# Norm rows multiplied out of a stationary root, and a final scaling on three engines

## What was changed

`row_of` no longer multiplies ones with a diagonal: the inverse root itself, read with a stride of zero, is the stationary operand, the identity is the moving one, and each half of the tokens has a matmul of its own. VectorE's diagonal goes. One `keep_clock` before the means goes ahead of ff1, and one goes between the means of the last norm. In gated attention a token panel is split by token tiles around the scores, `moba_normalise(2)` moves behind the gated product, and the wait for the values' copy moves behind two out2 panels. In the last norm ScalarE multiplies by the gain ahead of the row, VectorE then multiplies seven tiles by the row in two instructions, GpSimd multiplies the eighth by a copy of the row, and three stores take the place of four.

```diff
...
@@ -362,10 +362,10 @@
                     else:
                         free(rg, s)
                         sp.dma_start(raw[:, s, :], panels[(down + 3 * j) * SLOTS + N_MOD_FIRST + unit]).then_inc(landed[s], 16)
-            for q in range(4):
-                sp.wait_ge(S["fin_ok"], q + 1)
-                sp.dma_start(out[:, 2 * q:2 * q + 2, :], tmp_a[:, 2 * q:2 * q + 2, :]).then_inc(S["stored"], 16)
-            sp.wait_ge(S["stored"], 4 * 16)
+            for done, n, ks in (("fin_ok", 1, slice(0, 4)), ("fin_pool", 1, slice(7, 8)), ("fin_ok", 2, slice(4, 7))):
+                sp.wait_ge(S[done], n)
+                sp.dma_start(out[:, ks, :], tmp_a[:, ks, :]).then_inc(S["stored"], 16)
+            sp.wait_ge(S["stored"], 3 * 16)
 
         def need(eng, s, value):
 
@@ -462,6 +462,9 @@
             sum_squares(3)
 
             sum_squares(4)
+            pool.wait_ge(S["rr_ok"], 4)
+            nc.gpsimd.tensor_tensor(out=tmp_a[:, KT - 1], in0=tmp_a[:, KT - 1], in1=rr_sb[:], op=ALU.mult
+                                    ).then_inc(S["fin_pool"], 1)
 
 
         @block.scalar
...
@@ -934,13 +937,22 @@
                     last_tap(c, fconv_acc, fconv_w, fconv_b, S["ftap_act"])
                 split_hi(up + c + 1, SLOTS - 1)
 
+            def final_scaled(k):
+                nc.scalar.activation(tmp_a[:, k], xres[:, k], ACT.Copy, scale=col("final_g", k))
+
             for j in range(2):
                 for g in range(1 - j, 3 - j):
                     split_all(GROUP["down"] + 3 * j + g + 1)
                 if j == 1:
                     root_table()
-                squares(range(4 * j, 4 * j + 4), RES_DOWN)
+                for k in range(4 * j, 4 * j + 4):
+                    squares((k,), RES_DOWN)
+                    if k < KT - 1:
+                        final_scaled(k)
             root(4)
+            final_scaled(KT - 1)
+            act.wait_ge(S["rs_mm"], 6)
+            nc.scalar.copy(rr_sb[:], aux[:, 0, 0:T]).then_inc(S["rr_ok"], 1)
 
 
         @block.vector
@@ -992,13 +1004,7 @@
             def inverse(n, dst):
 
                 dve.wait_ge(S["rt_done"], n + 1)
-                step(nc.vector.reciprocal(dst, stat[:, 0]))
-
-            def broadcast(n, src, wait=True):
-
-                tt(out=diag[:], in0=spread(ident, 1, TT), in1=spread(src, 2, P), op=ALU.mult).then_inc(S["rs_done"], 1)
-                if wait:
-                    dve.wait_ge(S["rs_mm"], n)
+                return nc.vector.reciprocal(dst, stat[:, 0])
 
             rs_ps = aux[:, 3, 0:T]
 
...
@@ -1293,8 +1299,8 @@
             add_unit(0, (7,), 16, halves=1)
             split_lo(GROUP["ff1"], 1)
             dve.wait_ge(S["res_ok"], RES_OUT + KT)
-            inverse(1, stat[:, 1])
-            broadcast(1, stat[:, 1])
+            inverse(1, stat[:, 1]).then_inc(S["rs_done"], 1)
+            dve.wait_ge(S["rs_mm"], 1)
             norm_apply(1, lambda k: modc[:, 32 + k:33 + k], lambda k: modc[:, 24 + k:25 + k],
                        lambda k: split_lo(GROUP["ff1"], {3: 2, 7: 3}[k]) if k in (3, 7) else None)
 
@@ -1357,14 +1363,12 @@
             split_lo(i2, 3)
             dve.wait_ge(S["res_ok"], RES_FF2 + KT)
 
-            inverse(2, stat[:, 2])
+            step(inverse(2, stat[:, 2]))
             step(tt(out=stat[:, 3], in0=stat[:, 2], in1=aux[:, 2, TT:2 * TT], op=ALU.mult))
             tt(out=stat[:, 3], in0=stat[:, 3], in1=stat[:, 2], op=ALU.mult).then_inc(S["ratio_ok"], 1)
-            inverse(3, stat[:, 1])
-            step(tt(out=stat[:, 1], in0=stat[:, 1], in1=stat[:, 2], op=ALU.mult))
-            broadcast(2, stat[:, 1], wait=False)
+            step(inverse(3, stat[:, 1]))
+            tt(out=stat[:, 1], in0=stat[:, 1], in1=stat[:, 2], op=ALU.mult).then_inc(S["rs_done"], 2)
             dve.wait_ge(S["rr_ok"], 1)
-            broadcast(3, stat[:, 2], wait=False)
 
             def glr_scaled():
                 dve.wait_ge(S["glr_mm"], 1)
@@ -1515,12 +1519,12 @@
             tt(out=og2[:].rearrange("p h (t i) -> p (h t) i", t=TT), in0=spread(ident, 1, GLA_HEADS * TT),
                in1=spread(og_stat[:, 1], 2, P), op=ALU.mult).then_inc(S["og_diag"], 1)
             moba_max(2)
-            moba_normalise(2)
             dve.wait_ge(S["og_row"], 1)
             step(tt(out=og[:], in0=og[:], in1=proj_ps[:, 0].rearrange("p (n t) -> p n t", n=GLA_HEADS), op=ALU.mult))
             for h in range(GLA_HEADS):
                 last = stt(out=og[:, h], in0=og[:, h], scalar=col("gla_g", h), in1=gr_sb[:, h], op0=ALU.mult, op1=ALU.mult)
             last.then_inc(S["gla_f"], 1)
+            moba_normalise(2)
             split_lo(o2, 2)
             dve.wait_ge(S["gla_f"], 1)
             dve.wait_ge(S["gla_h"], 1)
@@ -1559,8 +1563,7 @@
             lo3((6, 7))
             split_lo(up, 3)
             dve.wait_ge(S["res_ok"], RES_OUT2 + KT)
-            inverse(4, stat[:, 1])
-            broadcast(4, stat[:, 1], wait=False)
+            inverse(4, stat[:, 1]).then_inc(S["rs_done"], 1)
             dve.wait_ge(S["rr_ok"], 3)
             norm_apply(3, lambda k: col("ffn_g", k), lambda k: zero8[:, k:k + 1],
                        lambda k: split_lo(up + 1, k // 2) if k % 2 else None, rs=rr_sb[:])
@@ -1623,12 +1626,10 @@
             add_unit(0, (7,))
             dve.wait_ge(S["res_ok"], RES_DOWN + KT)
 
-            inverse(5, stat[:, 1])
-            broadcast(5, stat[:, 1])
-            for k in range(KT):
-                last = stt(out=tmp_a[:, k], in0=xres[:, k], scalar=col("final_g", k), in1=rs_ps, op0=ALU.mult, op1=ALU.mult)
-                if k % 2:
-                    last.then_inc(S["fin_ok"], 1)
+            inverse(5, stat[:, 1]).then_inc(S["rs_done"], 1)
+            dve.wait_ge(S["rs_mm"], 5)
+            for ks in (slice(0, 4), slice(4, 7)):
+                tt(out=tmp_a[:, ks], in0=tmp_a[:, ks], in1=spread(rs_ps, 1, ks.stop - ks.start), op=ALU.mult).then_inc(S["fin_ok"], 1)
 
 
         @block.tensor
@@ -1727,10 +1728,10 @@
                         pe.wait_ge(x_ready[0], x_ready[1] + 2 * s + 2)
                     panel(g, s, par, act_hi, act_lo, 2 * s, s == 0, s == SLOTS - 1, rg)
 
-            def token_panel(g, s, par, k0, first=False, last=False):
+            def token_panel(g, s, par, k0, first=False, last=False, tiles=range(TT)):
 
                 pe.wait_ge(taken, landed_group(g) * SLOTS + (s + 1))
-                for t in range(TT):
+                for t in tiles:
                     dst = proj_ps[:, par, t * 512:t * 512 + 512]
                     for k in range(2):
                         wh, wl = w_hi[:, s, k * 512:k * 512 + 512], w_lo[:, s, k * 512:k * 512 + 512]
@@ -1738,7 +1739,8 @@
                         mm(dst, xh, wh, start=first and k == 0, stop=False)
                         mm(dst, xh, wl, start=False, stop=False)
                         ins = mm(dst, xl, wh, start=False, stop=last and k == 1)
-                ins.then_inc(used, 1)
+                if TT - 1 in tiles:
+                    ins.then_inc(used, 1)
 
             def mean_square(n, ks, weighted=False):
 
@@ -1755,10 +1757,13 @@
                 if KT - 1 in ks:
                     ins.then_inc(S["ms_mm"], 1)
 
-            def row_of(n):
+            def row_of(n, src=1, bank=3):
 
                 pe.wait_ge(S["rs_done"], n)
-                mm(aux[:, 3, 0:T], ones[:], flat(diag[:]), start=True, stop=True).then_inc(S["rs_mm"], 1)
+                for t in range(TT):
+                    ins = mm(aux[:, bank, t * P:t * P + P], spread(stat[:, src, t], 1, P), ident, start=t == 0, stop=True,
+                             skip_group_check=True)
+                ins.then_inc(S["rs_mm"], 1)
 
             def mod_sum(cols_ps, first=True, nts=range(8)):
 
@@ -1970,7 +1975,6 @@
                 unit_panel(GROUP["out"] + 1, s, 1, act_hi, act_pair, first_k(s), 4, s == 0)
             pe.wait_ge(S["res_ok"], RES_OUT + 4)
             by_tiles(GROUP["out"] + 1, (2, 3), 0, act_hi, act_pair, lambda s: first_k(s - 2), first=2, joined=True)
-            keep_clock(1)
             mean_square(1, (0, 6))
             mean_square(1, (7,))
             keep_clock(1)
@@ -2046,7 +2050,7 @@
                 pe.wait_ge(S["nrm_lo"], 2 * KT + 2 * s + 2)
                 panel(i2 + 1, s, 1, act_hi, act_lo, 2 * s, False, s == 3)
                 if s == 1:
-                    row_of(3)
+                    row_of(3, src=2)
 
             def level_mm(l):
                 if l == 0:
@@ -2155,14 +2159,15 @@
                     ins = mm(proj_ps[:, 0, h * TT + t:h * TT + t + 1], og2[:, h, t * P:t * P + P], avg_v[:, 0:1],
                              start=True, stop=True)
             ins.then_inc(S["og_ms"], 1)
+            token_panel(i2 + 5, 2, 1, 4, tiles=(0,))
             moba_scores(2)
             moba_turn(1)
-
-            token_panel(i2 + 5, 2, 1, 4)
             pe.wait_ge(S["og_diag"], 1)
             for b in range(2):
```

(15 more changed lines are left out.)

## The program it belongs to

```python
def first_block(...):
    ...
        x = x + g1 * (mixed @ w_out[l])
        h2 = rms_norm(x) * (1.0 + sc2) + sh2
        x = x + g2 * (jnp.square(jax.nn.relu(h2 @ w_ff1[l])) @ w_ff2[l])
    return rms_norm(x, final_norm_w)
...
def second_block(...):
    ...
        xn = rms_norm_2(x, attn_norm_g[l])
        proj = xn @ w_in[l]
        ...
        y_moba = merge_heads(moba_attention(mq, mk, mv))
        ...
        og = gla_attention(gq, gk, gv, split_heads(log_a, GLA_HEADS))
        og = og * lax.rsqrt(jnp.mean(og * og, axis=-1, keepdims=True) + EPS)
        og = og * gla_norm_g[l].astype(jnp.float32)[None, :, None, :]
        y_gla = merge_heads(og).astype(x.dtype) * jax.nn.silu(gr)
        x = x + jnp.concatenate([y_moba, y_gla], axis=-1) @ w_out[l]
        hn = rms_norm_2(x, ffn_norm_g[l])
        h = causal_dwconv(hn @ w_ffn_up[l], conv_w[l], conv_b[l])
        ...
        x = x + (jax.nn.silu(h_gate) * h_val) @ w_ffn_down[l]
    return rms_norm_2(x, final_norm_g)
```

## Baseline

| | |
|---|---|
| median of 3 runs | 933.76 us (932.61 to 934.38) |
| profiled execution, its time / its span | 932.68 us / 931.0 us |
| TensorE busy | 918.6 us, 99% of the span |
| VectorE / ScalarE / GpSimd busy | 709.8 / 561.6 / 93.7 us |
| mean granted TensorE clock | 0.996 |
| chain that ended last, by engine | PE 92%, DVE 4%, DMA 2%, issue 1%, ACT 1% |
| the four stores of the result | 256.0 KB each, 2.2 us from issue to landing |

### Its profile

How to read it: one execution, slowest core, us unless ns; L and a number is a source line. 1 busy time by engine, 2 the same in 40 slices (tenths; PEclk the granted TensorE clock), 3 DMA queues, 4 the chain that set the end, 5 groups by cost and what they waited for, 6 DMA issues and landing times.

```text
span 931.0 us, 17427 instructions
## 1 busy us (share of the span) xinstructions
PE 918.6 (99%) x6700; PEld 845.6 (91%) x6700; DVE 709.8 (76%) x964; ACT 561.6 (60%) x818; POOL 93.7 (10%) x81
## 2 busy tenths in 40 slices
PE   8999999999999999999999999999999999999997
PEld 5799999999899989989888888999878999999885
DVE  5957888889889968558777556679886798877654
ACT  4376655687877765446555345566665676666442
POOL 0000200023423300010000001303100100000000
PEclk9999999999999999999999999999999999999999
DMA  9954465577677756555666656536423365655661
GB/s 354 362 172 154 164 196 185 179 236 247 214 237 249 242 181 205 182 158 161 201 187 193 186 183 197 161 105 193 134 93 115 114 200 186 202 182 182 197 207 47
DMA packets 85708, 175.53 MB, mean 189 GB/s; under 512 B 5440, under 2 KB 46800, under 8 KB 85648
## 3 DMA queue, kind: packets, MB, share of 16 engines
q1 hardware_dynamic: 84528, 172.12, 56.9%
q10 hardware_dynamic: 752, 1.27, 0.5%
q0 software_dynamic: 368, 1.31, 0.4%
HBM read 173.63 MB, written 1.05 MB: 188 GB/s over the span
## 4 chain that ended last, share of the span: by engine, by line
PE 92%; DVE 4%; DMA 2%; issue 1%; ACT 1%; SPq 0%; DVEq 0%; ACTq 0%
PE proj_ps L1649 17%; PE proj_ps L1666 17%; PE proj_ps L1650 17%; PE proj_ps L1651 17%; PE proj_ps L1669 9%; DVE mod_acc L965 2%; PE proj_ps L1738 1%; PE proj_ps L1739 1%; PE proj_ps L1740 1%; PE aux L1766 1%; DMA mod_first<-in_panels 1%; PE aux L2070 1%; PE aux L2097 1%; PE aux L1753 1%; DMA raw<-in_panels 1%
## 5 line engine op out<-in xcount | busy, mean ns | idle before, releaser
L953 DVE TENSOR_TENSOR w_lo<-raw,w_hi 128x1024 fp32r<-128x1024 f32 x276 | 342.8, 1255 | 124.4 <-ACT w_hi L473 123.9
L473 ACT CAST w_hi<-raw 128x1024 fp32r<-128x1024 f32 x276 | 286.1, 1047 | 173.7 <-PE proj_ps L1651 69.8
L1649 PE MATMUL proj_ps<-act_pair,w_hi 128*128 128x256 f32 x1016 | 290.0, 285 | 0.0
L1651 PE MATMUL proj_ps<-act_pair,w_lo 128*128 128x256 f32 x1016 | 287.3, 283 | 0.0
L1650 PE MATMUL proj_ps<-act_pair,w_hi 128*128 128x256 f32 x1016 | 287.3, 283 | 0.0
L1649 PEld LDWEIGHTS proj_ps<-act_pair,w_hi 128*128 128x128 f32 x1016 | 194.6, 192 | 3.7 <-issue 1.7
L1650 PEld LDWEIGHTS proj_ps<-act_pair,w_hi 128*128 128x128 f32 x1016 | 194.8, 192 | 0.6
L1651 PEld LDWEIGHTS proj_ps<-act_pair,w_lo 128*128 128x128 f32 x1016 | 194.7, 192 | 0.0
L1666 PE MATMUL proj_ps<-ff_pair,w_hi 128*128 128x512 f32 x256 | 69.9, 394 | 0.0
L1666 PE MATMUL proj_ps<-act_pair,w_hi 128*128 128x512 f32 x248 | 67.7, 394 | 0.0
L437 POOL TENSOR_TENSOR tmp_b<-tmp_b 128x512 f32<-128x512 f32 x4 | 5.2, 1296 | 462.0 <-ACT tmp_b L496 462.0
(11 more groups left out here) (351 smaller groups left out, 1632.8 us busy)
## 6 DMA issues: line engine op xcount, KB each, us to landing
raw<-in_panels SPq DMA_DIRECT2D x308, 512.0 KB, 4.1
mod_first<-in_panels SPq DMA_DIRECT2D x16, 512.0 KB, 10.1
xres<-in_x_t SPq DMA_DIRECT2D x2, 512.0 KB, 5.6
out_t<-tmp_a SPq DMA_DIRECT2D x4, 256.0 KB, 2.2
wst<-in_ws_t POOLq DMA_DIRECT2D x1, 512.0 KB, 3.8
bs_sb<-in_bs_rows POOLq DMA_DIRECT2D x1, 512.0 KB, 4.5
level_sb<-in_levels ACTq DMA_DIRECT2D x1, 512.0 KB, 5.2
cols<-in_cols ACTq DMA_DIRECT2D x1, 267.0 KB, 5.3
```

The source lines that it names most:

```text
L473: nc.scalar.copy(w_hi[:, s, :], raw[:, s, :]).then_inc(hi_done, 1)
L953: tt(out=w_lo[:, s, :], in0=raw[:, s, :], in1=w_hi[:, s, :].bitcast(F32), op=ALU.subtract).then_inc(taken, 1)
L1649: mm(dst, hi, xh, start=first and k == 0 and nt % 2 == 0, stop=False, skip_group_check=True)
L1651: ins = mm(dst, lo, xh, start=False, stop=last and k == ks - 1, skip_group_check=True)
```

## Forecast, written ahead of the run

The prediction took the kernel as bound by TensorE nearly everywhere, gains lying where TensorE waits for a norm or the end is a chain. Sum: 0.7 + 0.3 + 0.9 - 0.3 = 1.6 us, 933.76 to about 932.1 us, range 930.7 to 933.6.

## Timing with the edit

The kernel needs nearly the same time, 0.38% less.

The changed kernel took 930.24 us (median of 11 executions, 928.94 to 932.38), beside 933.76 us for the kernel before (11 executions): ratio 0.9962, 95% interval 0.9948 to 0.9976, so 2.2 to 4.9 us less. The profiled execution of the changed kernel took 932.38 us, the longest of its eleven, with a span of 930.6 us.

The account below looks back on a forecast made before the run.

Parts of the forecast that it names:

- The diagonal: Ahead of ff1 and at the end: dropping its 0.42 us counts only 0.2 and 0.1 us, a zero matmul occupying TensorE meanwhile.
- the freed wait in gated attention: Ahead of out2: up to 0.7 us freed, most probably taken back by TensorE's own work and two more switches; 0.3 us counted.
- the extra passes: Norm rows of the second block, not waited for: four narrow passes for two wide ones cost TensorE perhaps 0.3 us in all.
- the new final scaling: At the end: two VectorE products for eight scalings of 3.22 us save 1.1 us, less some 0.3 us for the stores.
- the zero matmul ahead of ff1: Before the means ahead of ff1: without it the root starts 0.5 us sooner.
- Ahead of ff1: Chain from square to normalise before ff1: 0.7 us saved, carried on by a dense TensorE.
- In gated attention: Wait for the values' copy ahead of out2 moves behind two panels: 0.3 us saved.
- At the end: Last norm, final scaling and stores: 0.9 us saved in all.
- the time from the last product to the end: At the end: the larger last store (384 KB for 256 KB) and its turn behind GpSimd's store take some 0.3 us.
- The row without the diagonal: Last norm's row: 0.1 us saved, as the remaining zero matmul hides the diagonal's place.
- The rival, that GpSimd's tile comes late and holds up the last store: At the end, with passes and switches undoing the middle's gain: about 934.5 us; slower by over 0.2% had chance 0.07.

## Review

### Why the prediction was right in direction and too small

The forecast was faster, by 1.6 us to 932.1 us, with a range down to 930.7 us; the kernel took 930.24 us, and 930.07 us in a repeat, both below the range. The main cause of the gain is that three chains in which TensorE or the end waits for a norm became shorter: 0.83 us ahead of ff1, 0.56 us in gated attention and 0.81 us at the end, 2.20 us in all. Executions of both kernels at a mean granted clock of 0.998 or more differ by as much, 931.98 us less 929.79 us; from their scatter and their numbers (18 and 10) this difference is good to some 0.6 us (an estimate).

The step that failed is the counting of what is hidden or taken back. The diagonal was counted as nearly hidden, 0.2 us ahead of ff1 and 0.1 us at the end, and measured 0.36 and 0.43 us; the freed wait in gated attention was counted as 0.3 us and brought 0.56 us; the extra passes were charged 0.3 us and cost nothing that can be seen. Against these the new final scaling was counted as 0.8 us and brought 0.30 us. Together with the zero matmul ahead of ff1 (0.5 us counted, 0.47 us measured) that is 1.6 us forecast, where the stretches gave 2.20 us.

The other 1.3 us of the 3.5 us between the two kernels' first medians lie in none of the three chains, and their cause stays open. The eleven executions of the changed kernel had a mean granted clock of 0.9976; the clocks of the eleven of the kernel before are not on record. In the repeat the clocks were alike (0.9963 and 0.9962), and the averages differed by 2.05 us. The median of the kernel before was 933.76 us in the first comparison and 933.10 and 932.76 us in the later ones, and the profiles ended the work ahead of the first chain, which the change hardly touches, anywhere from 414.66 to 418.86 us. The forecast started from the first of these and had no term for such spread.

Step by step (a zero matmul is a `keep_clock`, whose result nobody reads; the row is the inverse root spread over all partitions):

- **Ahead of ff1** 0.7 us was forecast and 0.83 us came. Putting the zero matmul back cost 0.47 us, where 0.5 us was forecast. The mis-sized term is the diagonal: it was counted as 0.2 us, because the zero matmul behind the means was thought to occupy TensorE in the meantime. At full clock it didn't hold the row up: the row's passes started 0.23 us behind the inverse, and leaving the diagonal out brought 0.36 us.
- **In gated attention** 0.3 us was forecast, with TensorE's own work and two more switches taking back most of a freed wait of 0.7 us. They took little: out2 started 0.52 us earlier, and the stretch between the two norms fell from 322.43 to 321.87 us. With the old order back, the wait of 0.71 us ahead of out2 came back, and the stretch, less 1.57 us lost at half clock, was 322.46 us.
- **At the end** 0.9 us was forecast and 0.81 us came at full clock (8.44 us from the last square to the end before, 7.63 us after), but that the two are close is luck, as its parts were other ones. The scaling on three engines had been given 0.8 us and brought 0.30 us: with the old scaling put back the end took 7.93 us. The products are 1.1 us shorter, as forecast, yet the time from the last product to the end, charged 0.3 us more, grew by 0.8 us, from 2.68 to 3.44 us. The last store landed 3.0 us behind its issue, where each of the four before took 2.1 to 2.2 us. The likely reason, which no run with another split of the stores tests: the first store waits for four tiles instead of two, and then 1.05 MB in all has to be written, at about 400 GB/s. From the first store's issue to the end took 4.28 us. The row without the diagonal had been given 0.1 us, hidden by the zero matmul, and brought 0.4 us: with the diagonal put back the end took 8.06 us. The zero matmul left out between the last means had no term; put back, it made the end 7.77 us, so it is worth 0.14 us. (The three parts come to 0.87 us beside 0.81 us, as spans are read to 0.1 us.)
- **The extra passes** of the other two norm rows had been charged 0.3 us. They cost nothing that can be seen: from the first normalised tile ahead of ff1 to the inverse root of the next norm it took 188.72 us before and 188.71 us after, and in the stages behind it, up to gated attention's norm, the offset between the two traces moved by 0.03 us.
- The rival, that GpSimd's tile comes late and holds up the last store, fell: GpSimd ended at 929.09 us and VectorE's last product at 929.56 us, in the profile whose end was at full clock.

On the stores the Trainium skill's page "DMA: Bandwidth & Descriptors", section "Anatomy of one DMA — SWDGE (gpsimd) path", fits a transfer as about 2.0 us plus its bytes at 436 GB/s; an estimate from it for 1.05 MB as one transfer is 4.4 us. These stores are issued by SyncE and not on that path, but the measured 4.28 us, for three of them, is near it.

### What to carry to other kernels

When a chain of small steps between two engines ends a stage, subtract it step by step from the trace, and count a step as hidden only where the timeline shows another engine busy to the very end of it. Shorter arithmetic ahead of the final store pays only as far as the store starts earlier: look at when the first bytes can leave, and at how long all of them take. With effects of 0.1% on one core, compare executions of like granted clock, or stretches of the traces that had the same clock; medians of about a dozen executions mixed 2.2 us of work with 0.5 to 1.3 us of other things, while the stretch between the two norms repeated to 0.02 us in five profiles with the same order.

### What the runs showed that was not expected

In both profiles of the changed kernel TensorE's granted clock fell from full to half (2.4 to 1.2 GHz) some 1 us after it had waited 0.6 us for the last square, and the end met it. The zero matmul behind the means then did hold the row up, which started 0.72 us behind the inverse in the first of them (0.24 us at full clock); the row's eight passes took 1.92 us instead of 1.05 us, and the stretch from the last square to the end 8.54 and 8.68 us instead of 7.63 us. With gated attention's old order the same fall came there (8.24 us), and another at 690 us, where TensorE had been busy all of the 4 us before. With the diagonal back it fell at 416.7 us, ahead of ff1. On the clock the Trainium skill's page "TensorE: Matmul & The Clock Gate", section "Part 1: The HAM clock gate", says that the gate follows how busy the engine has been recently. The traces bear that out only in part: of six profiles with the wait of 0.6 us between the last means three met the fall in the row and three kept full clock through it. The two without the wait, that of the kernel before and that with the zero matmul put back there, kept it as well. Which moment the fall meets stays open, and so does whether a zero matmul in that wait would prevent it.
